# Expert-choice mixer: prompt rows of all experts gathered, turned and modulated once per layer, in the choice stage

**Trace summary.** The page is one execution under the profiler, slowest core; times in us unless marked ns, Lnnn a source line. Parts: engine busy times, 40 slices in busy tenths (PEclk is TensorE's granted clock), DMA queues, the critical chain, the costliest instruction groups (busy, mean ns, idle before and its releaser), DMA issues.

```text
span 2579.3 us, 49722 instructions
## 1 busy us (share of the span) xinstructions
PE 2401.7 (93%) x19674; PEld 1735.1 (67%) x19674; DVE 1211.0 (47%) x2626; ACT 633.9 (25%) x1405; POOL 730.7 (28%) x780
## 2 busy tenths in 40 slices
PE   7999899999996899999989998999999939999994
PEld 5888766565553677878778885656555438787873
DVE  2666555558875321211246665465688461212122
ACT  2554322213221111111145542221222211111111
POOL 0000144446320233333300003444643012333322
PEclk8999999999998799999989999999999959999997
DMA  9543322124534978788664442212345248888865
GB/s 320 199 148 124 126 91 88 54 95 160 176 140 167 327 267 305 263 301 274 209 215 140 141 157 76 79 67 74 125 169 188 87 179 292 296 283 282 296 233 165
DMA packets 224987, 475.67 MB, mean 184 GB/s; under 512 B 27726, under 2 KB 82094, under 8 KB 222382
## 3 DMA queue, kind: packets, MB, share of 16 engines
q1 hardware_dynamic: 204206, 416.63, 44.9%
q0 software_dynamic: 14336, 37.76, 5.9%
q10 hardware_dynamic: 6272, 18.87, 2.0%
HBM read 392.07 MB, written 81.15 MB: 183 GB/s over the span
## 4 chain that ended last, share of the span: by engine, by line
PE 84%; DVE 6%; DMA 3%; issue 3%; POOL 2%; ACT 1%; SPq 1%; POOLq 0%; DVEq 0%; PEld 0%; ACTq 0%; PEldq 0%
PE bank L915 19%; PE bank L884 14%; PE bank L1019 9%; PE bank L925 9%; PE bank L891 8%; PE bank L877 5%; PE bank L834 5%; PE bank L865 3%; PE bank L870 3%; PE bank L933 2%; DVE work L1770 2%; PE bank L1127 2%; DMA work<-in_w_ada_dram 2%; PE bank L842 1%; ACT work L1411 1%
## 5 line engine op out<-in xcount | busy, mean ns | idle before, releaser
L915 PEld LDWEIGHTS bank<-work 128*128 128x128 f32 x4096 | 510.4, 191 | 16.6 <-issue 16.6
L915 PE MATMUL bank<-work 128*128 128x144 f32 x4096 | 511.7, 288 | 2.0 <-DVE work L1770 2.0
L1411 ACT ACTIVATE work<-bank 128x256 f32<-128x256 f32 (+4 forms) x606 | 230.1, 407 | 1018.7 <-PE bank L915 331.7
L884 PE MATMUL bank<-work 128*128 128x512 f32 (+1 forms) x1152 | 462.5, 552 | 13.5 <-ACT work L1411 6.5
L884 PEld LDWEIGHTS bank<-work 128*128 128x128 f32 x1152 | 212.9, 191 | 218.0 <-issue 202.1
L1770 DVE TENSOR_TENSOR work<-work 128x256 f32<-128x256 f32 (+10 forms) x588 | 323.1, 593 | 50.1 <-ACT work L1411 31.2
L1411 ACT ACTIVATE work<-work 128x256 f32<-128x256 f32 (+5 forms) x390 | 217.5, 591 | 447.7 <-DVE work L1926 190.7
L1770 DVE TENSOR_TENSOR work<-bank,work 128x144 f32<-128x144 f32 (+2 forms) x200 | 82.4, 419 | 506.1 <-ACT work L1411 504.6
L2561 POOL DMA_INDIRECT x_d<-work x128 | 167.8, 1311 | 428.0 <-DVE work L2022 398.7
L925 PE MATMUL bank<-work 128*128 128x512 f32 x512 | 236.3, 605 | 0.0
L1019 PE MATMUL bank<-work 128*128 128x512 f32 x512 | 230.9, 599 | 3.0 <-ACT work L1411 3.0
(11 more groups left out here) (188 smaller groups left out, 2417.3 us busy)
## 6 DMA issues: line engine op xcount, KB each, us to landing
work<-in_w_gate_dram SPq DMA_DIRECT2D x32, 2048.0 KB, 9.3
work<-in_w_up_dram SPq DMA_DIRECT2D x32, 2048.0 KB, 14.3
work<-in_w_down_dram SPq DMA_DIRECT2D x32, 2048.0 KB, 12.1
work<-in_w_ada_dram SPq DMA_DIRECT2D x32, 1024.0 KB, 5.5
work<-sum_d SPq DMA_DIRECT2D x18, 1024.0 KB, 5.0
work<-in_w_ada_dram SPq DMA_DIRECT2D x8, 2048.0 KB, 12.1
work<-in_w_in_dram SPq DMA_DIRECT2D x8, 2048.0 KB, 15.6
hT_d<-work SPq DMA_DIRECT2D x18, 512.0 KB, 4.6
```

The costliest lines, as they stand in the source:

```text
L884: mm = pe.matmul(bank[:, bk, 0:w.shape[-1]], h[:, ch, :], w[:, ch, :], start=(ch == 0), stop=(ch == DC - 1))
L915: mm = pe.matmul(bank[:, 4 + f, o:o + CAP_S + CAP_P], w[:, ch, f * P:(f + 1) * P], e_xt[:, ch, :], start=(ch == 0), stop=(ch == DC - 1))
L1411: return act.activation(out, in_, func, **kw)
```

**Timings so far.**

| what | value |
|---|---|
| time, median of 3 | 2583.6 us (2583.47 to 2585.79) |
| profiled execution, its own time | 2581.15 us |
| span of the profiled execution | 2579.3 us |
| TensorE matmul busy | 2401.7 us (93%) |
| VectorE / ScalarE / GpSimd busy | 1211.0 / 633.9 / 730.7 us |
| chain that ended last | TensorE 84%, VectorE 6%, DMA 3% |
| gate/up matmuls (L915), share of that chain | 19% |
| turns (L834), share of that chain | 5% |
| granted TensorE clock, mean | 0.963 |

**Computes.**

```python
def expert_choice_ffn(h, w_router, w_gate, w_up, w_down):
    B, N, D = h.shape
    cap = EC_CAPACITY_FACTOR * N // N_EXPERTS      # 16 of the prompt, 128 of the sample
    aff = jax.nn.softmax((h @ w_router).astype(jnp.float32), axis=-1)
    gate, idx = lax.top_k(jnp.swapaxes(aff, 1, 2), cap)
    xs = jax.vmap(lambda hb, ib: hb[ib])(h, idx)
    hid = jax.nn.silu(jnp.einsum("becd,edf->becf", xs, w_gate)) * jnp.einsum("becd,edf->becf", xs, w_up)
    ys = jnp.einsum("becf,efd->becd", hid, w_down) * gate[..., None].astype(h.dtype)
    return jax.vmap(lambda yb, ib: jnp.zeros((N, D), yb.dtype).at[ib.reshape(-1)].add(yb.reshape(-1, D)))(ys, idx)
```

**Modification.** The two first rounds' lists of the prompt are stored to DRAM (`pick_d`), loaded back with one row number per partition, and used by two indirect DMAs of 128 rows each, which fetch the prompt rows of all 16 experts into `e_pr`, in the second buffer of the down weights. TensorE turns them in the choice stage, after the turn of the lists; ScalarE scales and shifts them into `e_xpt`. In the loop the gather, the turns, and the scale and shift of the prompt rows are gone; VectorE copies 128 x 128 values from `e_xpt` into `e_xt`. The load of the second down weights waits for the new turns. A start-up semaphore is merged with another.

```diff
-        e_xp = take(D)
+        e_pr = [e_wd[1].rearrange("p f c -> p (f c)")[:, i * D:(i + 1) * D] for i in range(2)]
+        e_xpt = work[:, WORK - 4 * D:WORK - 2 * D].rearrange("p (e c s) -> p e c s", e=NE, c=DC)
+        k_pi = take(2)
+        PICKED = ((1, 2), (3, 6))
...
 # SyncE, choice stage
                 load_gate_up(l, 1, 1)
+                sp.wait_ge(sem["k_aT"], by("k_aT", nl))
+                sp.sem_inc(tick, 1)
                 load_down(l, 1, 1)
                 meet(sp, l, 5)
...
 # TensorE, turn_rows
                     mm.then_inc(sem["e_xT"], 1)
-                for ch in range(DC):
-                    mm = turn(bank[:, 2, ch * CAP_P:(ch + 1) * CAP_P], e_xp[0:CAP_P, ch * P:(ch + 1) * P], CAP_P)
-                mm.then_inc(sem["e_xT"], 1)
...
 # TensorE, end of the choice stage
                 mm.then_inc(sem["k_T"], 1)
+                pe.wait_ge(sem["k_at"], by("k_at", nl))
+                pe.wait_ge(sem["k_pr"], by("k_pr", nl))
+                for i in range(2):
+                    for ch in range(DC):
+                        mm = turn(bank[:, PICKED[i][ch // 4], (ch % 4) * P:(ch % 4 + 1) * P], e_pr[i][:, ch * P:(ch + 1) * P])
+                    mm.then_inc(sem["k_aT"], 1)
                 barrier(pe, l, 5)
...
 # ScalarE, end of the choice stage
                 if nl < DEPTH:
                     early(nl)
+                for i in range(2):
+                    act.wait_ge(sem["k_aT"], by("k_aT", nl, 2 + i))
+                    for ch in range(DC):
+                        ev(e_xpt[:, 8 * i:8 * i + 8, ch, :], bank[:, PICKED[i][ch // 4], (ch % 4) * P:(ch % 4 + 1) * P].rearrange("p (e s) -> p e s", s=CAP_P),
+                           ACT.Identity, scale=scale2[:, 0, ch:ch + 1], bias=shift2[:, 0, ch:ch + 1])
                 barrier(act, l, 5)
...
 # VectorE, modulate_d
-                dve.wait_ge(sem["e_xT"], by("e_xT", n, 3))
-                tt(e_xt[:, :, CAP_S:], bank[:, 2, 0:DC * CAP_P].rearrange("p (a b) -> p a b", b=CAP_P), bc(scale2[:, 0, :], CAP_P))\
-                    .then_inc(sem["e_xtd"], 1)
-                dve.wait_ge(sem["e_xtd"], by("e_xtd", n, 1))
-                tt(e_xt[:, :, CAP_S:], e_xt[:, :, CAP_S:], bc(shift2[:, 0, :], CAP_P), ALU.add).then_inc(sem["e_xtd"], 1)
+                dve.tensor_copy(e_xt[:, :, CAP_S:].unsqueeze(1), e_xpt[:, bass.ds(e, 1), :, :]).then_inc(sem["e_xtd"], 1)
...
 # GpSimd, gather
-                    pool.tensor_copy(e_i[0:CAP_P, 1:2].bitcast(U32), k_idx[0:CAP_P, 1, bass.ds(e, 1)].bitcast(U32)).then_inc(sem["e_ic"], 1)
...
-                    pool.indirect_dma_start(e_xp[0:CAP_P, :], None, xn_d, bass.IndirectOffsetOnAxis(ap=e_i[0:CAP_P, 1:2].bitcast(U32), axis=0))\
-                        .then_inc(sem["e_xg"], 16)
...
 # GpSimd, choice stage
-                pool.wait_ge(sem["k_r"], by("k_r", nl))
+                pool.wait_ge(sem["k_r"], by("k_r", nl, 3 * (CAP_P // 8)))
                 for name in ("r_xst", "r_nst"):
                     pool.wait_ge(sem[name], by(name, l * NT + NT))
                 pool.sem_inc(tick, 1)
+                pool.dma_start(pick_d, k_i[64:64 + NE, 0:CAP_P].bitcast(U32)).then_inc(sem["k_pr"], 16)
+                pool.wait_ge(sem["k_pr"], by("k_pr", nl, 16))
+                pool.sem_inc(tick, 1)
+                pool.dma_start(k_pi.bitcast(U32), pick_d.rearrange("(i e) s -> (e s) i", i=2), allow_slow_non_contiguous=True).then_inc(sem["k_pr"], 16)
+                pool.wait_ge(sem["k_pr"], by("k_pr", nl, 32))
+                pool.sem_inc(tick, 1)
+                for i in range(2):
+                    pool.indirect_dma_start(e_pr[i], None, xn_d, bass.IndirectOffsetOnAxis(ap=k_pi[:, i:i + 1].bitcast(U32), axis=0)).then_inc(sem["k_pr"], 16)
+                pool.wait_ge(sem["k_r"], by("k_r", nl))
                 pool.sem_inc(tick, 1)
                 gather(0, l * NE + 1)
```

More of the change, by code:

```diff
@@ L146, in trunk @@
         sum_d = nc.dram_tensor("sum_d", (NT * 16, P), F32).ap()
+        pick_d = nc.dram_tensor("pick_d", (NE, CAP_P), U32).ap()
         cst = sb("cst", [P, C_N])
@@ L425, in trunk @@
             "r_xst": 16, "r_nst": 16,
-            "k_mx": 3, "k_e": 1, "k_soft": 4, "k_aT": 1, "k_at": 1, "k_r": 3 * (CAP_S // 8) + 5, "k_done": 2, "k_T": 1,
-            "e_w0": 32, "e_w1": 32, "e_d0": 16, "e_d1": 16, "e_ic": 1, "e_jc": 1, "e_gc": 1, "e_xg": 32, "e_xT": 3, "e_xtd": 2,
+            "k_mx": 3, "k_e": 1, "k_soft": 4, "k_aT": 3, "k_pr": 64, "k_at": 1, "k_r": 3 * (CAP_S // 8) + 5, "k_done": 2, "k_T": 1,
+            "e_w0": 32, "e_w1": 32, "e_d0": 16, "e_d1": 16, "e_ic": 1, "e_jc": 1, "e_gc": 1, "e_xg": 16, "e_xT": 2, "e_xtd": 1,
             "e_xta": 1, "e_gu": 4, "e_sg": 4, "e_h": 4, "e_dn": 3, "e_y": 3, "e_sc": 16, "e_scp": 64,
@@ L433, in trunk @@
             COUNTS[f"w_{group}"] = 16 * sum(len(W_BLOCKS[tag]) for tag in group)
-        SWDGE = ("e_xg", "e_sc", "e_scp")
+        SWDGE = ("k_pr", "e_xg", "e_sc", "e_scp")
         for name, k in COUNTS.items():
@@ L439, in trunk @@
             ctx.enter_context(nc.semaphore(x)) for x in ("const_in", "rest_in", "mask_in", "cond_in"))
-        dve_once, act_once, pool_once, primed = (
-            ctx.enter_context(nc.semaphore(x)) for x in ("dve_once", "act_once", "pool_once", "primed"))
+        dve_once, act_once, pool_once = (
+            ctx.enter_context(nc.semaphore(x)) for x in ("dve_once", "act_once", "pool_once"))
         def row_bc(v, n):
@@ L666, in _ @@
             load_early(0, 3)
-            sp.wait_ge(primed, 1)
+            sp.wait_ge(pool_once, 3)
             load_x(0, 0, 1)
@@ L1079, in _ @@
             pe.wait_ge(act_once, 2)
-            pe.wait_ge(primed, 1)
+            pe.wait_ge(pool_once, 3)
             for l in range(DEPTH):
@@ L1417, in _ @@
             ev(cond_wide[:, :, 0:2], cond[:, :, :]).then_inc(act_once, 1)
-            act.wait_ge(primed, 1)
+            act.wait_ge(pool_once, 3)
             def early(l):
@@ L1740, in _ @@
                 ev(lg_all[:, :, :], lg_all[:, :, :], ACT.Exp).then_inc(sem["k_e"], 1)
-                act.wait_ge(sem["k_aT"], by("k_aT", nl))
+                act.wait_ge(sem["k_aT"], by("k_aT", nl, 1))
                 ev(aff_two[0], bank[0:LISTS, 1, :]).then_inc(sem["k_at"], 1)
@@ L1781, in step @@
                 dve.wait_ge(dve_once, once[0])
-            dve.wait_ge(primed, 1)
+            dve.wait_ge(pool_once, 3)
             def lower_bounds():
@@ L1987, in tile_l, with modulate_d @@
                                     bank[:, 6 + d, 0:256].rearrange("p (a b) -> p a b", a=4)).then_inc(sem["l_incD"], 1)
-            def modulate_d(n):
+            def modulate_d(e, n):
                 dve.wait_ge(sem["e_xT"], by("e_xT", n, 1))
@@ L2308, in _ @@
                 dve.tensor_copy(k_val[:, 1, :], k_s[:, 0, 64:64 + NE])
-                dve.tensor_copy(k_idx[0:CAP_P, 1, :].bitcast(U32), k_s[0:CAP_P, 1, 64:64 + NE])
                 tt(k_w[:, 0, :], v0, v1, ALU.is_ge)
@@ L2319, in _ @@
                 barrier(dve, l, 5)
-                modulate_d(l * NE + 1)
+                modulate_d(0, l * NE + 1)
                 with dve.Fori(0, NE - 1) as e:
@@ L2324, in _ @@
                     times_up(n)
-                    modulate_d(n + 1)
+                    modulate_d(e + 1, n + 1)
                     weighted(e, n)
@@ L2353, in _ @@
             pool.wait_ge(pool_once, 2)
-            pool.sem_inc(primed, 1)
+            pool.sem_inc(pool_once, 1)
             def rstd(src, mid, out, ss, rv, rs, used, n):
@@ L2539, in gather @@
                         pool.sem_inc(tick, 1)
-                    pool.tensor_copy(e_i[:, 0:1].bitcast(U32), k_idx[:, 0, bass.ds(e, 1)].bitcast(U32))
-                    pool.tensor_copy(e_i[0:CAP_P, 1:2].bitcast(U32), k_idx[0:CAP_P, 1, bass.ds(e, 1)].bitcast(U32)).then_inc(sem["e_ic"], 1)
+                    pool.tensor_copy(e_i[:, 0:1].bitcast(U32), k_idx[:, 0, bass.ds(e, 1)].bitcast(U32)).then_inc(sem["e_ic"], 1)
                     pool.wait_ge(sem["e_ic"], by("e_ic", n))
```

**Predicted.** TensorE was taken to set the expert loop's pace, 26.26 us per expert. The terms summed as 2583.6 - 18.0 + 2 - 1 = 2566.6 us, with a range of 2561 to 2573.

**After the run.** Run time went down by 0.9%.

The median fell from 2583.53 us (2583.11 to 2585.79, 4 runs) to 2561.39 us (2559.78 to 2562.39, 4 runs), by 22.1 us; the ratio is 0.991 with a 95% interval of 0.9898 to 0.9923. The prediction was 2566.6 us, 17.0 us less than before; the measured median lies at the lower end of its range, 2561 to 2573.

What follows compares the result with a forecast made beforehand.

Steps and rivals of the forecast that it cites:

- the eight small ones cost 0.60 us: Expert loop: 16 turns take 1.47 us, eight full ones 0.87 elsewhere; dropping eight small ones saves 30 x 0.60 = 18.0 us.
- The charge of 2 us for the gather in the choice stage: First layer's choice stage: gathering 1.05 MB takes 3.6 us on busy DMA engines, 2 us of it counted on the path.
- The 1 us expected from the shorter gather and turns at the start of the first loop: First layer: the shorter gather and the missing small turns were worth about 1 us.
- the second layer's choice stage came out even: Second layer: ScalarE's later arrival cancels what the shorter gather and missing small turns give; net zero.
- The forecast's terms, 2108.2 + 1.9 + 6: Second choice stage: last list turn 2108.2 us, eight turns 1.9, 16 ScalarE evictions 6; ScalarE arrives near 2116.3, gather released TensorE 2116.12.
- The list's store, load and gather ended in time: Choice stage: they start after two of VectorE's sixteen rounds and should end before the last.
- the saved DMA, copy and VectorE steps in the loop were covered: Expert loop: these saved steps were mostly covered already, so no gain was counted for them.

**Why the prediction was right in its mechanism and too small in its size.**

**The main cause.** TensorE sets the pace of the expert loop without a gap, and the change takes eight turns of 16 prompt rows out of each step. A step fell from 26.26 to 25.47 us, by 0.79 us; 30 such steps make 23.7 us, a little more than the 22.1 us measured. With the eight small turns put back alone into the changed kernel, as turns of a constant that nobody reads, a step took 26.26 us again and the kernel 2582.52 us, 3.1 us less than the kernel before in the same runs (2585.66 us). With them alone left out of the kernel before, a step took 25.47 us and the kernel 2563.48 us, 22.2 us less.

**The step that was mis-sized** is "the eight small ones cost 0.60 us": they cost 0.79 us. The 0.60 was worked out from the turns' own pieces of the chain, 1.47 less 0.87 us, and these pieces did shrink by just that. But the first half of the down projection behind them also shrank, from 3.63 to 3.44 us. That is 0.19 us for each of 30 experts, 5.7 us, and by itself more than the 5.1 us between forecast and measurement. The profile held the sign of it: in the mixing stage eight 512-column matmuls behind the eight full turns take 3.44 us, and in the loop eight such matmuls behind the small turns take 3.63:

```profile
2034.79 3.44 PE bank L1019 x8
```

The prediction compared turns with turns and took the neighbour's length as fixed. With the small turns moved between the full ones the down half was 3.44 us, but the turns took 1.62 us and the step 26.22; so the extra comes with the small turns and shows in the piece behind them. How it divides is less sure than its sum: the pieces go by the ends of matmuls, which are modelled, and by the starts the turns cost 0.69 us more and the down half 0.10. The second half of down, which the change leaves alone, also takes 3.63 us in every kernel; it stands behind 32 matmuls with weights of only 16 columns.

**The charge of 2 us for the gather in the choice stage** didn't show: without the list, the gather, the turns and the evictions the two choice stages took 57.19 and 52.25 us, with them 57.30 and 52.50. In the first layer the chain runs there through the conditioning weights and the matmuls on them, not through VectorE's rounds. The gather may have delayed these weights, by 0.8 us in the pair compared. But in the execution with the gather the column matmuls behind them took 1.88 instead of 3.50 us, at a granted clock of 1.00 instead of 0.50, and the first expert's gather was 1.5 us longer. Which of these the added traffic causes can't be told from one execution each: three kernels with the added work took 57.30 to 58.16 us for the first stage, three without it 57.17 to 59.32.

**The 1 us expected from the shorter gather and turns at the start of the first loop** didn't show in that stage (57.17 before, 57.30 after): the first expert's gather alone took 8.30 us to land, where before its sample and prompt gathers together had landed 7.85 us after the first issue. A gain of that kind lay elsewhere: the wait for the last expert's gather in the first layer, some 0.8 us over two steps before, was gone.

**What was right:** the second layer's choice stage came out even (52.72 and 52.50 us), with ScalarE's evictions in place of the gather as the last wait, and they took 5.68 us for 6 forecast. (The forecast's terms, 2108.2 + 1.9 + 6, give 2116.1 us for ScalarE's arrival and not 2116.3; nothing hangs on it.) The list's store, load and gather ended in time: the second gather was issued at 834.3 and 2083.3 us, gathers landed at most 8.5 us after issue, and the rounds ended near 851 and 2099 us. And the saved DMA, copy and VectorE steps in the loop were covered, as a step of 25.47 us with all of them still there shows; the last expert of the first layer is the exception named above.

**What stays open:** in the profiled pair the loops gained 25.5 us and the span 20.2. The stretches outside the change were 5.4 us longer in that pair; over six kernels they spread over 3.4 and 2.5 us without following the change in the first, so most of it is chance of the two executions, but a small part in the second isn't excluded. Without these stretches the span would have fallen by 25.6 us; that the forecast of 17.0 missed by 5.1 us and not by 8 or 9 is in part luck.

**What to carry to other kernels.**

Many small operations on TensorE in a loop that TensorE bounds are worth collecting into full-width ones outside, if another engine holds the stage where they go. When an operation is taken from between two others, compare the neighbours as well: find a place in the same profile where the neighbour stands behind something else, and take its length from there. A stage bound by a long chain on one engine (here VectorE's 16 rounds in the second layer) can take in a chain of three DMAs, if their landing times are added up first.

**What the runs showed of the hardware.**

A small turn is not small in its weight load. The timeline of an earlier step in the loop of the kernel before, weight loads (PEld) and matmuls (PE) from the full turns to the down projection (start, us, instructions; the PE row of the turns holds all 16):

```profile
909.47 0.92 PEld L834 LDWEIGHTS bank<-cst,work 128*128 128x128 f32 x8
909.59 1.63 PE L834 MATMUL bank<-cst,work 128*128 128x128 f32 x16
...
910.55 0.57 PEld L834 LDWEIGHTS bank<-cst,work 16*128 16x128 f32 x8 [0.17 <-issue]
...
911.14 0.30 PEld L925 LDWEIGHTS bank<-work 128*128 128x128 f32 x2
911.15 3.70 PE L925 MATMUL bank<-work 128*128 128x512 f32 x8
```

and of the kernel after:

```profile
911.46 0.92 PEld L841 LDWEIGHTS bank<-cst,work 128*128 128x128 f32 x8
911.59 1.04 PE L841 MATMUL bank<-cst,work 128*128 128x128 f32 x8
...
912.35 0.30 PEld L929 LDWEIGHTS bank<-work 128*128 128x128 f32 x2
...
912.46 3.60 PE L929 MATMUL bank<-work 128*128 128x512 f32 x8
```

Eight loads of 16 rows by 128 columns need 0.57 us, against 0.92 us for eight of 128 by 128: an eighth of the data in 62% of the time. Over 11 experts the mean load of 16 rows was recorded with 136 ns and that of 128 rows with 141 ns. The Trainium skill, "TensorE: Matmul & The Clock Gate", section "LDWEIGHTS (loading the stationary operand)", says that a load's time goes by the columns of the stationary operand and not by its rows; the two means agree with it.

In the kernel after, the down weights' first load begins 0.89 us after the first turn's load, right at the end of the eight, and its matmul 0.11 us behind it. Behind the small turns load and matmul begin within 0.01 us of each other. So the load, 189 ns in the mean, runs ahead of its matmul behind a full turn and lies open behind a small one. With the small turns moved between the full ones, the full turn behind them is the one whose load and matmul begin together (both at 936.60 us), and the down load is ahead again (936.99 us, its matmul 937.10). The loads also pause for 0.17 us between the last full turn and the first small one, where the kernel after has no pause. By the starts of the matmuls, first turn to first down matmul, the turns take 1.56 us before and 0.87 after, 0.69 us apart; by the ends it was 0.60. That the open loads are the whole of the extra fits these rows, but no run changed a load's length by itself.
